# Input split moved into the recurrent stage, one direction's coefficients at a time, and attention divided after its second product

### Which function is being tuned?

```python
hx = modulate(rmsnorm(x, norm1_g), mx[0], mx[1])      # 1024 tokens; hc the same on 256 context tokens
# three mixers share the input hx, hc @ w_in; this is the recurrent one
def lru_coeffs(u, gate_w, gate_b, lam):
    pre = jnp.einsum('blki,gkij->gblkj', ub, gate_w).reshape(2, b, l, LRU_WIDTH)
    pre = pre + gate_b[:, None, None, :]
    r, i = jax.nn.sigmoid(pre[0]), jax.nn.sigmoid(pre[1])
    log_a = -LRU_C * r * jax.nn.softplus(-lam)
    return jnp.exp(log_a), jnp.sqrt(-jnp.expm1(2.0 * log_a)) * (i * u)
# lru_mixer: u = conv4(x part) + bias; for 2 directions h = scan(a, b), context first; out = (h0 + h1) * gelu(y)
# swa_mixer: 8 query blocks of 128, 8 heads, keys = 3 blocks of the band + 256 context keys + a sink column
p = jax.nn.softmax(jnp.concatenate([s_loc, s_ctx, sink_col], axis=-1), axis=-1)
o = p[..., :w3] @ v_window + p[..., w3:w3 + lc] @ v_context
# then delta-rule mixer, gated merge, expert-choice feed-forward with 16 experts
```

### What does the change do?

The modulation and the high/low split of the hidden state leave `front` and are done in `lru`. There the first two `x` projections are made together, channel group by channel group, each group as soon as it is split; VectorE makes the low parts of their weights. The jobs have a new order, and the late pieces are spread otherwise. ScalarE computes sigmoid, tanh, exp and sqrt of one direction at a time. The stores of the recurrent output are issued by ScalarE instead of SyncE. In attention the probabilities are turned undivided; the reciprocals are spread over partitions by a product with the identity (64-row halves), kept beside the turned probabilities, and the output of the value product is multiplied by them when it leaves PSUM. The buffer of turned probabilities has three places instead of two.

```diff
...
-            for k in range(KD):
-                act.wait_ge(s_mod, 2 * k + 2)
-                for plain_k, high, low, _ in spans(k):
-                    nc.scalar.copy(high, plain_k).then_inc(s_hi, 1)
...
-            def low(k):
-                dve.wait_ge(s_hi, 2 * k + 2)
-                for plain_k, high, low_k, _ in spans(k):
-                    op = v.tensor_tensor(low_k, plain_k, high.bitcast(F32), ALU.subtract)
-                op.then_inc(s_ld, 1)
-
-            for k in range(KD + 2):
-                if k < KD:
-                    for plain_k, high, low_k, s in spans(k):
-                        v.tensor_scalar(plain_k, plain_k, core.scale1[:, k, s:s + 1], shift1[:, k, s:s + 1],
-                                        ALU.mult, ALU.add).then_inc(s_mod, 1)
-                if k >= 2 and k - 2 not in LOW_POOL:
-                    low(k - 2)
-            dve.wait_ge(s_ld, KD - len(LOW_POOL))
-
-        @block.gpsimd
-        def _(pool):
-            for k in LOW_POOL:
-                pool.wait_ge(s_hi, 2 * k + 2)
-                for plain_k, high, low_k, _ in spans(k):
-                    op = nc.gpsimd.tensor_tensor(low_k, plain_k, high.bitcast(F32), ALU.subtract)
-                op.then_inc(s_lp, 1)
-            pool.wait_ge(s_lp, len(LOW_POOL))
...
-        JOBS = [("x", 0), ("x", 1), ("g", 0), ("g", 1), ("x", 2), ("g", 2), ("g", 3), ("x", 3), ("y", 0), ("g", 4), ("g", 5),
-                ("y", 1), ("g", 6), ("g", 7), ("y", 2), ("y", 3)]
-        LATE = dict(x=2, g=2, y=4)
+        JOBS = [("x", 0), ("x", 1), ("x", 2), ("g", 0), ("g", 1), ("x", 3), ("g", 2), ("y", 0), ("g", 3), ("g", 4), ("y", 1),
+                ("g", 5), ("y", 2), ("g", 6), ("g", 7), ("y", 3)]
+        LATE = dict(x=2, g=2, y=3)
         NLATE = 4 * KD
         def late_after(i):
-            before = sum(LATE[kind] for kind, _ in JOBS[:i])
+            if i < 2:
+                return range(0)
+            before = sum(LATE[kind] for kind, _ in JOBS[2:i])
             return range(min(before, NLATE), min(before + LATE[JOBS[i][0]], NLATE))
...
-
-            def store(c):
-                sp.wait_ge(s_mul, c + 1)
-                sp.dma_start(core.gy_dram[:, c, :], hs[:, c % 2, CTX:]).then_inc(s_out[c % 2], 16)
...
-                if kind == "y" and c >= 1:
-                    store(c - 1)
-            store(C5 - 1)
...
+            def hidden_low(k):
+                pool.wait_ge(s_hi, 2 * k + 2)
+                for plain_k, high, low_k, _ in spans(k):
+                    op = g.tensor_tensor(low_k, plain_k, high.bitcast(F32), ALU.subtract)
+                op.then_inc(s_lp, 1)
...
-            low(0)
-            low(1)
+            for k in range(1, KD, 2):
+                hidden_low(k)
             low(2)
+            low(3)
             input_gated(0)
             input_gated(1)
-            low(3)
+            low(4)
             input_gated(2)
             input_gated(3)
-            low(4)
             low(5)
             input_gated(4)
+            low(6)
             input_gated(5)
-            low(6)
+            low(7)
             input_gated(6)
             input_gated(7)
-            low(7)
...
-                pe.wait_ge(s_wl, j + 1)
+                pe.wait_ge(s_wl, j - 1)
...
+            def first_two():
+                for k in range(KD):
+                    pe.wait_ge(s_lp if k % 2 else s_ld, k // 2 + 1)
+                    for j in range(2):
+                        if k == 0:
+                            pe.wait_ge(s_wld, j + 1)
+                        for t0, n, at in PIECES:
+                            o = bank_of("x", j) + at
+                            mm = three(nc, flat[:, o:o + n], (wh[:, j, k, :], wl[j][:, k, :]), core.h(k, t0, n), k == 0, k == KD - 1)
+                        if k == KD - 1:
+                            mm.then_inc(s_mx, 1)
...
-                if kind == "g":
+                if i == 0:
+                    first_two()
+                elif kind == "g":
                     gates(c)
-                else:
+                elif i > 1:
                     project(kind, c)
...
-            def sigmoids(n):
+            def coefficients(n):
                 c, d = divmod(n, 2)
+                j = d * C5 + c
                 if c:
                     act.wait_ge(s_unit, n - 1)
...
-
-            def decays(c):
-                act.wait_ge(s_ri, 4 * c + 4)
-                act.wait_ge(s_par, 1)
-                for d in range(2):
-                    j = d * C5 + c
-                    nc.scalar.activation(T[:, d, :], R[:, d, :], ACT.Tanh, scale=par[:, 4, j:j + 1])
-                for d in range(2):
-                    j = d * C5 + c
-                    nc.scalar.activation(R[:, d, :], R[:, d, :], ACT.Exp, scale=par[:, 5, j:j + 1]).then_inc(s_et, 1)
-                act.wait_ge(s_et, 2 * c + 2)
-                for d in range(2):
-                    nc.scalar.activation(S[:, d, :], T[:, d, :], ACT.Sqrt).then_inc(s_sq, 1)
+                act.wait_ge(s_ri, 2 * n + 2)
+                if n == 0:
+                    act.wait_ge(s_par, 1)
+                nc.scalar.activation(T[:, d, :], R[:, d, :], ACT.Tanh, scale=par[:, 4, j:j + 1])
+                nc.scalar.activation(R[:, d, :], R[:, d, :], ACT.Exp, scale=par[:, 5, j:j + 1]).then_inc(s_et, 1)
+                act.wait_ge(s_et, n + 1)
+                nc.scalar.activation(S[:, d, :], T[:, d, :], ACT.Sqrt).then_inc(s_sq, 1)
...
+            def store(c):
+                act.wait_ge(s_mul, c + 1)
+                act.dma_start(core.gy_dram[:, c, :], hs[:, c % 2, CTX:]).then_inc(s_out[c % 2], 16)
...
-            high(0)
-            high(1)
+            for k in range(KD):
+                act.wait_ge(s_mod, 2 * k + 2)
+                for plain_k, hid_high, low_k, _ in spans(k):
+                    nc.scalar.copy(hid_high, plain_k).then_inc(s_hi, 1)
+                if k == 1:
+                    high(0)
+                    high(1)
             keep_x(0)
             keep_x(1)
             high(2)
-            sigmoids(0)
-            sigmoids(1)
             high(3)
-            decays(0)
             keep_x(2)
+            coefficients(0)
+            coefficients(1)
+            keep_x(3)
             high(4)
-            sigmoids(2)
-            sigmoids(3)
-            decays(1)
-            keep_x(3)
+            coefficients(2)
+            gelu(0)
+            coefficients(3)
             high(5)
-            gelu(0)
-            sigmoids(4)
-            sigmoids(5)
+            store(0)
+            coefficients(4)
+            gelu(1)
             high(6)
-            decays(2)
-            gelu(1)
-            sigmoids(6)
-            sigmoids(7)
+            coefficients(5)
+            store(1)
+            gelu(2)
             high(7)
-            decays(3)
-            gelu(2)
+            coefficients(6)
+            coefficients(7)
+            store(2)
             gelu(3)
+            store(3)
...
+            def hidden_low(k):
+                dve.wait_ge(s_hi, 2 * k + 2)
+                for plain_k, hid_high, low_k, _ in spans(k):
+                    op = v.tensor_tensor(low_k, plain_k, hid_high.bitcast(F32), ALU.subtract)
+                op.then_inc(s_ld, 1)
+
+            def first_low(j):
+                dve.wait_ge(s_wh, j + 1)
+                v.tensor_tensor(wl[j][:], w[j][:], wh[:, j].bitcast(F32), ALU.subtract).then_inc(s_wld, 1)
+
+            for k in range(KD + 1):
+                if k < KD:
+                    for plain_k, hid_high, low_k, n in spans(k):
+                        v.tensor_scalar(plain_k, plain_k, core.scale1[:, k, n:n + 1], core.mods[:, k, n:n + 1],
+                                        ALU.mult, ALU.add).then_inc(s_mod, 1)
+                if k % 2 and k >= 1:
+                    hidden_low(k - 1)
+                if k in (2, 3):
+                    first_low(k - 2)
...
             convolve(2)
+            gated(0)
             unit(2)
             unit(3)
             convolve(3)
-            gated(0)
+            gated(1)
             unit(4)
             unit(5)
-            gated(1)
+            gated(2)
             unit(6)
+            unit(7)
+            gated(3)
             late_rows()
-            unit(7)
-            gated(2)
-            gated(3)
-            dve.wait_ge(s_lb, 4)
...
-        PT = sb("swa_PT", [P, 2, 10, P])
-        sc = sb("swa_cols", [P, 2, 3, 2])
+        PT = sb("swa_PT", [P, 3, 11, P])
+        sc, rc = sb("swa_cols", [P, 2, 2, 2]), sb("swa_recips", [P, 4, 2])
...
-                pe.wait_ge(s_p, 2 * p + 2)
+                pe.wait_ge(s_e, 2 * p + 2)
+                pe.wait_ge(s_rc, p + 1)
...
-                    if j in (3, 7, 9):
+                    if j in (3, 7):
                         tr.then_inc(s_tr, 1)
+                for kv in range(SKV):
+                    mm = nc.tensor.matmul(flat[64 * kv:64 * kv + 64, TURNED + 10 * P:TURNED + 11 * P],
```

(49 more changed lines are left out.)

### What did one profiled run look like?

The page is one execution under the profiler, slowest core; times in us unless marked ns, Lnnn a source line. Parts: engine busy times, 40 slices in busy tenths (PEclk is TensorE's granted clock), DMA queues, the critical chain, the costliest instruction groups (busy, mean ns, idle before and its releaser), DMA issues. The chain is left out here.

```text
span 2912.1 us, 43435 instructions
## 1 busy us (share of the span) xinstructions
PE 2544.3 (87%) x17870; PEld 2010.8 (69%) x17870; DVE 1871.8 (64%) x1846; ACT 1390.3 (48%) x1353; POOL 1402.0 (48%) x589
## 2 busy tenths in 40 slices
PE   3885978899888999898798935999999999999998
PEld 1653856578756777676676724888888888888886
DVE  5455556466233333333545476899999999999997
ACT  4352245345222222222443323666767667666664
POOL 2231258422132233221442033977777777777775
PEclk7997889999989999999898967999999999999999
DMA  5432100113222222221552244999999999999995
GB/s 204 139 122 72 59 1 1 35 55 111 92 97 86 78 81 96 74 74 49 216 218 81 87 202 174 373 372 372 375 373 375 375 371 374 374 372 375 374 376 187
DMA packets 102925, 576.51 MB, mean 198 GB/s; under 512 B 9973, under 2 KB 45941, under 8 KB 74618
## 3 DMA queue, kind: packets, MB, share of 16 engines
q1 hardware_dynamic: 95290, 537.70, 48.7%
q0 software_dynamic: 4608, 16.78, 2.4%
q10 hardware_dynamic: 2880, 19.92, 1.8%
HBM read 530.85 MB, written 43.52 MB: 197 GB/s over the span
## 5 line engine op out<-in xcount | busy, mean ns | idle before, releaser
L2527 DVE TENSOR_TENSOR moe_w_low<-moe_w,moe_w_high_sb 128x3072 fp32r<-128x3072 f32 x189 | 910.6, 4830 | 92.9 <-ACT moe_w_high_sb L2480 92.9
L2372 POOL TENSOR_TENSOR moe_w_low<-moe_w,moe_w_high_sb 128x1024 fp32r<-128x1024 f32 (+1 forms) x192 | 769.2, 4064 | 401.0 <-ACT moe_w_high_sb L2480 399.6
L2480 ACT CAST moe_w_high_sb<-moe_w 128x4096 fp32r<-128x4096 f32 x192 | 699.3, 3642 | 157.3 <-PE ps L2401 144.7
L2401 PE MATMUL ps<-moe_w_high_sb,moe_xT_high 128*128 128x512 f32 x1024 | 404.8, 395 | 24.0 <-POOL moe_w_low L2372 19.8
L2401 PE MATMUL ps<-moe_w_high_sb,moe_xT_low 128*128 128x512 f32 x1024 | 399.9, 390 | 0.0
L2401 PE MATMUL ps<-moe_w_low,moe_xT_high 128*128 128x512 f32 x1024 | 399.7, 390 | 0.0
L2401 PEld LDWEIGHTS ps<-moe_w_high_sb,moe_xT_high 128*128 128x128 f32 x1024 | 192.8, 188 | 72.7 <-POOL moe_w_low L2372 31.2
L2401 PEld LDWEIGHTS ps<-moe_w_high_sb,moe_xT_low 128*128 128x128 f32 x1024 | 192.8, 188 | 40.9
L2401 PEld LDWEIGHTS ps<-moe_w_low,moe_xT_high 128*128 128x128 f32 x1024 | 192.9, 188 | 38.8
L2401 PE MATMUL ps<-moe_w_high_sb,moe_hiddenT_high 128*128 128x512 f32 x512 | 203.7, 398 | 0.0
L2401 PE MATMUL ps<-moe_w_high_sb,moe_hiddenT_low 128*128 128x512 f32 x512 | 199.7, 390 | 0.0
(11 more groups left out here) (393 smaller groups left out, 5276.9 us busy)
## 6 DMA issues: line engine op xcount, KB each, us to landing
moe_w<-w_experts SPq DMA_DIRECT2D x192, 2048.0 KB, 9.8
late_w_sb<-w_ada SPq DMA_DIRECT2D x32, 512.0 KB, 4.8
gdns_tiles<-gdn_tiles ACTq DMA_DIRECT2D x16, 1024.0 KB, 5.9
gate_logits<-gain_and_affinities SPq DMA_DIRECT2D x48, 256.0 KB, 2.1
mix_w_branch<-w_mix SPq DMA_DIRECT2D x16, 768.0 KB, 6.6
mix_sigmoids<-gate_logits SPq DMA_DIRECT2D x16, 768.0 KB, 4.4
w_ada_sb<-w_ada SPq DMA_DIRECT2D x8, 1024.0 KB, 12.2
gdn_w_in<-w_cols SPq DMA_DIRECT2D x16, 512.0 KB, 4.3
```

The lines of the kernel that those rows point to most:

```text
L2372: g.tensor_tensor(wl[j % RING][:, a:], w[j % RING][:, a:], wh[:, j % SPLIT, a:].bitcast(F32), ALU.subtract).then_inc(s_lop, 1)
L2401: mm = nc.tensor.matmul(out, lhs(a, k), rhs(b, k), start=(first and n == 0 and m == 0), stop=(last and n == len(ks) - 1 and m == 2))
L2480: nc.scalar.copy(wh[:, j % SPLIT, :], w[j % RING][:]).then_inc(s_hi, 1)
L2527: v.tensor_tensor(wl[j % RING][:, 0:DVE_COLS], w[j % RING][:, 0:DVE_COLS], wh[:, j % SPLIT, 0:DVE_COLS].bitcast(F32), ALU.subtract).then_i ...
```

### How long did it take before?

| quantity | value |
|---|---|
| time, median of 3 runs | 2910.92 us (2908.06 to 2916.13) |
| profiled execution, its own time | 2913.89 us |
| profiled execution, span | 2912.1 us |
| busy share of the span | PE 87%, DVE 64%, ACT 48%, POOL 48% |
| `lru`: first matmul starts, last matmul issued, last DVE operation ends | 78.0, 271.2, 284.6 us |
| PE busy in 171 to 183, 183 to 195, 216 to 247 us | 12.0, 7.1, 16.2 us |
| `swa_attend`: first matmul starts, last DVE operation ends | 390.1, 540.9 us |
| PE and POOL busy in 390 to 541 us | 125.8, 119.9 us |
| ScalarE table loads in `lru` (by the listing of lines) | 15 of 1.283 us, with one more before the first weight split |

### Faster or slower?

The edit saved 1.1% of the run time.

The kernel after takes 2880.98 us (median of 4 runs, 2879.18 to 2883.89) against 2911.83 us before: ratio 0.9891, 95% interval 0.9877 to 0.9904, so 31 us or 1.1% less. The prediction, 2853 us in a range of 2834 to 2877, overstated the gain by about a factor of two.

The account below looks back on a forecast made before the run. It took TensorE's idle head, mutual waits of ScalarE, VectorE and TensorE in the recurrent stage, and GpSimd's division in attention as bounds. 2911 - 38 (recurrent stage) - 20 (attention) = 2853 us, range 2834 to 2877.

Parts of the forecast that it names:

- The first projections start at about 55 instead of 78 us: Head of the recurrent stage: projections start after two groups are split and weights' low part made; 17 us remain.
- A direction passes every 11 us or so: Recurrent stage: ScalarE's 10.3 us beside VectorE's 8 to 10.5 us; stage ends near 246 instead of 284.6 us.
- The table loads: Recurrent stage, adverse case: 12 extra ScalarE loads of 1.28 us lie on the coefficient chain, adding 15 us; slower, chance 0.02.
- The wait of 11.1 us for the queued store: Recurrent stage: the scan once waits 11.1 us for a store queued behind other loads; its removal is within the 38 us.
- Without GpSimd a pair of attention: Attention: a pair falls from 4.37 to 3.43 us without the wait for GpSimd's division; 17 us over some 28 pairs.
- The small products: Attention: two small added TensorE products cost about 0.25 us a pair, making a pair 3.7 to 3.8 us.
- the backlog and the start: Attention: the 11.25 us backlog at the end falls away, about 5 us showing, less some 2 us for a slower start.

### Why was the prediction wrong: half the gain, by two paces read too fast?

The main cause of the measured 31 us is two of the parts, nearly additive: the new attention and the early start of the recurrent stage's first projections. The new attention, put alone into the old kernel, took 2899.7 us, 13 us less. The early start is the rest: with the split alone put back into the front stage the new kernel took 2898.2 us, 17 to 19 us more than with it. All else that changed in the recurrent stage came to nothing in sum: that kernel, which has everything but the early split, is as fast as the one with the new attention alone (ratios 0.9958 and 0.9954).

Point by point:

- *The first projections start at about 55 instead of 78 us, and 17 us of it remain.* Right: 53.6 us, and 17 to 19 us by the kernel with the split put back.
- *A direction passes every 11 us or so, the stage ends near 246 us.* This step failed, and it is the larger one. The first unit (the scan of one chunk and direction, with the steps before it) came at 120.8 us, near the predicted 118, but a direction took 18.6 us (19.8 in the old kernel), and the stage ended at 267.2 us. The prediction took ScalarE's 10.3 us and VectorE's 8 to 10.5 us as the pace and left out TensorE's list, in which products of this stage, other projections and pieces of the late product stand in a fixed order and share two PSUM regions. TensorE is busy for 104.6 of the 130.4 us from the first unit to the last, 14.9 us a direction even without its waits. With the loads of the late weights left out the kernel took 2860.3 us, 20 us less, and a direction (231.22 - 121.48) / 7 = 15.7 us, though ScalarE and VectorE did the same work: these waits were not hidden behind a coefficient chain. The sum itself also has a gap: eight steps of 11 us from 118, two convolutions of 5.7, a gating of 1.2 and late rows of 5.0 end at about 224 us and not at 246, so some 22 us of it have no named source, and by its own pace the prediction would have missed the end of the stage by twice as much.
- *The table loads are on ScalarE's path, 12 more of them, 15 us in the stage, and might eat the gain.* There were 13 more, 28 instead of 15, and they did not eat it: with ScalarE's functions in pairs of directions again and 10 loads fewer the kernel took 2898.5 us, 18 us more. One direction at a time pays in the new order mostly because the last scans start sooner: the seventh unit started 3.0 us after the end of the last gate product, and 16.3 us after it with pairs. Some 4 us more come ahead of that product, where PSUM is read sooner; TensorE's wait for the sigmoid was 21.2 us with pairs and 7.6 us without. That this 18 us does not stand in the total means that the other new parts cost about as much when it is missing: the parts are not additive. No run has pairs in the old order beside the early start, so what single directions bring there is open.
- *The wait of 11.1 us for the queued store falls away.* It did, yet no experiment moves the store alone, so its worth is open.
- *Without GpSimd a pair of attention takes 4.37 - 0.94 = 3.43 us, and 3.7 to 3.8 with the small products.* This term was wrong: with the division left out of the old kernel and nothing in its place a pair took 3.77 us, and it took 3.98 us after the change. The prediction subtracted idle time of the weight loads, 0.94 us a pair, which TensorE's matmuls partly cover, as if TensorE itself had idled; the old kernel's matmuls waited for GpSimd only 1.14 us in two pairs, 0.57 us a pair. The small products were sized rightly, 3.98 - 3.77 = 0.21 us against 0.25. From the first scores to the last it is (526.21 - 390.06) - (495.17 - 369.94) = 10.9 us less instead of 17, and the end gave 2.4 us, near the 3 us that the backlog and the start were given. So attention gave 13.3 us and not 20.

The Trainium skill, page "Perfetto Trace Analysis", section "Identifying the Most-Contended Engine", advises to judge TensorE's headroom by the share of its weight loads and its use of the peak, not by busy matmul time. In the new attention the measurement differs for the first of these: weight loads were busy in 7.84 of 10 us and matmuls in 10.00, with no engine waited for, and the pace agrees with a full TensorE, since the added small products made a pair 0.21 us longer.

### What carries over to other kernels?

When an engine is taken out of a loop, the next floor is the distance between successive matmul groups in the stretches without a wait; idle time of the weight loads is no measure of what can be won; the wait of the matmuls themselves is. In a stage with an in-order list on TensorE, a pace is found by walking that list with its PSUM regions and its loads, not by adding up the elementwise engines. Work that only delays the first product is worth most of its length, here 17 to 19 of 23.5 us. When several orders change together, the parts should be measured in pairs, since one may only repay what another costs.

### What did the runs show of the hardware?

A switch of ScalarE's table costs its load and no more here, as the timeline of the kernel after shows (start us, us):

```profile
116.84 1.36 ACT L564 ACTIVATE lru_R<-lru_R,lru_par 128x1280 f32<-128x1280 f32 x1
118.22 1.28 ACT L566 ACT_TABLE_LOAD   x1
119.52 1.27 ACT L566 ACTIVATE lru_S<-lru_T 128x1280 f32<-128x1280 f32 x1
```

From the end of one function to the start of the next it is 119.52 - 118.20 = 1.32 us. The Trainium skill, page "ScalarE: Activation LUTs", section "What ACT_TABLE_LOAD costs", gives about 1.28 us for the load and some 1.38 us more for a drain; the second is not seen in this trace.

Waits of 3.4 to 4.2 us of TensorE for the late weights were followed by a stretch at 1.2 GHz, the lower of its two levels: a gate product took 6.1 to 6.5 us behind such a wait and 4.6 us without, so a wait of 4 us cost nearly 6. Two windows inside the gate product of 6.54 us that starts at 164.12 us, behind a wait of 3.93 us, show both levels (PE busy us, granted clock, DMA share, GB/s):

```profile
164.20:166.20 2.00, 2.00 (x4) 0.50 0.45 142
...
168.20:170.20 2.00, 2.00 (x7) 1.00 0.00 0
```

The gate product that starts at 115.12 us, behind a wait of 0.79 us, took 4.57 us.
